# A ring of 188 weight tiles in place of 132, its room taken from the samples' state rows

## The edit

`RING` goes from 132 to 188 tiles, `NLOADSEM` from 24 to 30, `LEAD` from 72 to 110; `SLAG` stays at 56. Several ranks in `RANK` get other numbers, so the order changes on every engine. The ring takes 56 x 256 = 14336 bytes more a partition. STF shrinks to the prompt's 2 rows (cleared by a memset on POOL instead of loaded) and a buffer SF holds the samples' rows of one FFN layer: SP loads it before the layer (`sfin`), stores it after (`sfout`), and loads the next only then. STP shrinks to the prompt's 15 rows; the samples' pooling rows come in by 8 loads (`spin`), once lane 2 has done its last down product of layer 1, into places of IN[2] and JUNK that are free then and one small buffer, and go out by 8 stores (`spout`), each after its chunk. `cvout`, `pfout` and these have places of their own in SP's list. New waits: `phin` for all 8 loads, the products of lane 2 in layer 2 and the final norms for the 8 stores. The arithmetic is the same.

```diff
-RING = 132
-NLOADSEM = 24
-LEAD = 72
+RING = 188
+NLOADSEM = 30
+LEAD = 110
 SLAG = 56
...
-RANK = {"stat": 0, "rsq": 2.5, "nrm": 2, "y": 3.5, "res": 0.5, "acc": 3, "lastacc": 1, "sq": 4, "lastsq": 1, "vcp": 1,
-        "gmul": 1.5, "aid": 2, "amul": 2.5, "head": 4.5, "taps": 4, "silu": 4.5, "umul": 3.5, "vsq": 2, "vsum": 2, "vrs": 3,
-        "vn": 0.5, "sb": 2, "bmul": 0, "lastres": 0, "zhi": 0, "zlo": 2, "pool": 4, "phin": 1.5, "phout": 5, "xin": 0,
-        "yst": 0, "mm": 3, "ogrp": 3, "bv": 3, "bs": 3, "cg": 3, "pz": 3, "py": 3}
+RANK = {"stat": 1, "rsq": 1.5, "nrm": 2, "y": 4, "res": 0.5, "acc": 3, "lastacc": 2.5, "sq": 2, "lastsq": 5, "vcp": 3.5,
+        "gmul": 3, "aid": 2.5, "amul": 3.5, "head": 4.5, "taps": 2.5, "silu": 0, "umul": 2, "vsq": 2, "vsum": 3, "vrs": 0.5,
+        "vn": 4, "sb": 1.5, "bmul": 0, "lastres": 3, "zhi": 4, "zlo": 3, "pool": 4.5, "phin": 4.5, "phout": 5, "xin": 0,
+        "yst": 0, "mm": 3, "ogrp": 3, "bv": 3, "bs": 4, "cg": 3, "pz": 3, "py": 1.5, "sfin": 0, "sfout": 0,
+        "pfout": 0, "spin": 0, "spout": 0, "cvout": 0}
...
+                if c == 0:
+                    done = [self.by["ogrp", 0, 1, "dn", KC - 1, 2, 15]] + [p for p in self.pieces if p.kind == "vsq"]
+                    spin = [self.add("spin", (x,), "sp", 0.45, lands=3.0, after=done, signals=("d_stp",), c=x, t=2, done=done)
+                            for x in range(KC)]
+                    spout = []
+                hin = self.add("phin", (pi, t, c), "act", 0.2, after=[self.by["stat", pi, name, t]] + spin, takes="hf", signals=("phin",), pi=pi, t=t, c=c)
                 us = 1.0 + 0.35 * (c // 2 + 1)
                 p = self.add("pool", (pi, t, c), "dve", us, after=[rs, hin, before], signals=("nrm",),
                              key3=key, pi=pi, t=t, c=c, goff=goff)
-                self.add("phout", (pi, t, c), "act", 0.2, after=[p], gives=hin, signals=("phout",), pi=pi, t=t, c=c)
+                out1 = self.add("phout", (pi, t, c), "act", 0.2, after=[p], gives=hin, signals=("phout",), pi=pi, t=t, c=c)
+                self.add("spout", (c,), "sp", 0.45, lands=3.0, after=[out1], signals=("d_op",), c=c, t=2, kept=out1)
...
+                if t == 2 and m == 0:
+                    halo = self.add("sfin", (i,), "sp", 0.45, lands=3.0, after=[self.by["sfout", i - 1]] if i else [],
+                                    signals=("d_sf",), i=i, t=2)
+                    if i == 0:
+                        halo.ready = 50.0
+                    rows = [self.by["spout", c] for c in range(KC)] if i == 2 else []
+                v = self.add("head", key, "act", self.cost(t, 1.6, 1.0), after=[gg, kept, halo if t == 2 else None], takes="gt", gives=gg,
                              signals=("hin", "idn", "hout"), t=t, i=i, m=m, pi=pi)
                 self.by[("hout",) + key] = v
+                if m == MC - 1 and t == 2:
+                    self.add("sfout", (i,), "sp", 0.45, lands=3.0, after=[v], signals=("d_sfo",), i=i, t=2, kept=v)
+                if m == MC - 1 and (pi, t) == (1, 1):
+                    self.add("pfout", (i,), "sp", 0.45, lands=3.0, after=[v], signals=("d_of",), i=i, t=1, kept=v)
...
-                mul = self.add("umul", key, "dve", self.cost(t, 0.7, 0.3), after=[silu, ga], gives=(ga, v),
+                mul = self.add("umul", key, "dve", self.cost(t, 0.7, 0.3), after=[silu, ga] + (rows if t == 2 else []), gives=(ga, v),
...
+            if nt == 8:
+                self.add("cvout", (), "sp", 0.45, lands=3.0, after=[vn], signals=("d_cv",), t=2)
+            if pi == 1:
+                vsq.after.append(self.by["nrm", 0, f"m{DEPTH}", 1, KC - 1])
...
-        STF = sb("STF", (128, DEPTH, MC, 34))
-        STP = sb("STP", (128, KC, 255))
+        STF = sb("STF", (128, DEPTH, MC, 2))
+        SF = sb("SF", (128, MC, 32))
+        STP = sb("STP", (128, KC, 15))
+        SROW7 = sb("SROW7", (128, 240))
...
+        def pool_rows(c):
+
+
+            if c == 7:
+                a = SROW7[:, :]
+            elif c > 4:
+                a = JUNK[:, :, :].rearrange("p x f -> p (x f)")[:, (c - 5) * 480:(c - 4) * 480].bitcast(F32)
+            else:
+                a = IN[2][:, c * 480:(c + 1) * 480].bitcast(F32)
+            return a
...
+                    if d["where"] == "y":
+                        w.wait_ge("d_op", 16 * KC)
...
-                    w.wait_ge("d_stp", 16)
+                    w.wait_ge("d_stp", 16 * KC)
                     e.copy(out=HFS[d["place"]][:, :, 0:15],
-                           in_=STP[:, c, 15:255].rearrange("p (s t) -> p s t", t=15)).then_inc(S["phin"], 1)
+                           in_=pool_rows(c).rearrange("p (s t) -> p s t", t=15)).then_inc(S["phin"], 1)
...
+                    if (t, d["i"]) == (2, 2):
+                        w.wait_ge("d_op", 16 * KC)
...
+            e.memset(STF[:, :, :, :], 0.0)
...
-                e.dma_start(out=STP[:, :, :], in_=st_p[:, :, :]).then_inc(S["d_stp"], 16)
-                w.wait_ge("vn", O.count("vn", "vn", 0, 8))
-                e.dma_start(out=o_cv[:, :], in_=VNF[:, :]).then_inc(S["d_cv"], 16)
...
+                if p.kind == "sfin":
+                    if d["i"] == 0:
+                        w.wait_ge("w17", 16)
+                    else:
+                        w.wait_ge("d_sfo", 16 * d["i"])
+                    e.dma_start(out=SF[:, :, :], in_=st_f[:, d["i"], :, 2:34]).then_inc(S["d_sf"], 16)
+                    continue
+                if p.kind == "sfout":
+                    w.wait_ge("hout", of(d["kept"], "hout"))
+                    e.dma_start(out=o_f[:, d["i"], :, 2:34], in_=SF[:, :, :]).then_inc(S["d_sfo"], 16)
+                    continue
+                if p.kind == "pfout":
+                    w.wait_ge("hout", of(d["kept"], "hout"))
+                    e.dma_start(out=o_f[:, d["i"], :, 0:2], in_=STF[:, d["i"], :, :]).then_inc(S["d_of"], 16)
...
+                if p.kind == "spin":
+                    w.wait_ge("grp", of(d["done"][0], "grp"))
+                    w.wait_ge("vsq", max(of(q, "vsq") for q in d["done"][1:]))
+                    e.dma_start(out=pool_rows(d["c"]), in_=st_p[:, d["c"], 15:255]).then_inc(S["d_stp"], 16)
+                    continue
+                if p.kind == "spout":
+                    w.wait_ge("phout", of(d["kept"], "phout"))
+                    e.dma_start(out=o_p[:, d["c"], 15:255], in_=pool_rows(d["c"])).then_inc(S["d_op"], 16)
```

More of the change, by code:

```diff
@@ L228, in norm @@
             if where == "pool":
-                hin = self.add("phin", (pi, t, c), "act", 0.2, after=[self.by["stat", pi, name, t]], takes="hf", signals=("phin",), pi=pi, t=t, c=c)
+                if c == 0:
[4 more added lines that the diff above has]
+                hin = self.add("phin", (pi, t, c), "act", 0.2, after=[self.by["stat", pi, name, t]] + spin, takes="hf", signals=("phin",), pi=pi, t=t, c=c)
                 us = 1.0 + 0.35 * (c // 2 + 1)
@@ L730, in kept_before @@
             q = by.get(("hout", pi, d["i"], conv, d["m"], t))
-            w.wait_ge("d_sta" if conv == "ain" else "d_stf", 16)
+            if conv == "ain":
+                w.wait_ge("d_sta", 16)
+            elif d["t"] == 2:
+                w.wait_ge("d_sf", 16 * (d["i"] + 1))
+            else:
+                w.wait_ge("const", 1)
             if q is not None:
@@ L974, in act_program @@
                     w.wait_ge("nrm", O.count("nrm", "pool", *p.key))
-                    e.copy(out=STP[:, c, 15:255].rearrange("p (s t) -> p s t", t=15),
+                    w.wait_ge("phin", O.count("phin", "phin", *p.key))
+                    e.copy(out=pool_rows(c).rearrange("p (s t) -> p s t", t=15),
                            in_=HFS[r][:, :, 8:23]).then_inc(S["phout"], 1)
@@ L1246, in constants @@
             def constants(w):
-                w.wait_ge("w17", 16)
-                e.dma_start(out=STF[:, :, :, :], in_=st_f[:, :, :, :]).then_inc(S["d_stf"], 16)
                 w.wait_ge("w23", 16)
```

26 lines of the change are left out of this document (17 added, 9 removed).

## The program it belongs to

```python
def pool_mixer(h, prev, start_pos, w_group, scale):
    xp = jnp.concatenate([prev, h], axis=1)
    # per group of 256 channels: mean over a window of 2, 4, 8 or 16 rows
    ...
    return y * scale, xp[:, -POOL_STATE:]

def conv_ffn(h, prev, w_up, w_conv, b_conv, w_down):
    g, a = jnp.split(h @ w_up, 2, axis=-1)
    gc, new_prev = causal_dwconv3(g, prev, w_conv)
    return (jax.nn.silu(gc + b_conv) * a) @ w_down, new_prev

for i in range(DEPTH):
    h = rmsnorm(x, g_mix[i])
    ...                      # mixer by i % 3
    x = x + y
    h = rmsnorm(x, g_ffn[i])
    y, st = conv_ffn(h, ffn_prev[i], f_w_up[i], f_conv[i], f_conv_b[i], f_w_down[i])
    x = x + y
```

## The kernel as it stood

| what | us |
|---|---|
| median of 3 runs | 2778.35 |
| fastest | 2777.75 |
| profiled execution, its time | 2777.13 |
| its span, slowest core | 2775.6 |
| spans of the 8 cores | 2759.1 to 2775.6 |
| TensorE busy | 2690.8 (97%) |
| VectorE busy | 1667.7 (60%) |
| ScalarE busy | 1260.3 (45%) |
| mean granted TensorE clock | 0.988 |
| weight stream, share of the 16 DMA engines | 44.2% |

### Profiler output for the unedited kernel

One profiled execution on the slowest core, in us unless ns is written; L12 is line 12 of the kernel. 1 busy time (PEld: TensorE's weight loads), 2 busy tenths in 40 slices (PEclk: granted clock), 3 DMA queues, 4 the chain that ended last, 5 costly groups with the idle time before them and its releaser, 6 DMA issues.

```text
span 2775.6 us, 46546 instructions; the slowest of 8 cores (2759.1 to 2775.6 us)
## 1 busy us (share of the span) xinstructions
PE 2690.8 (97%) x14954; PEld 1315.0 (47%) x14954; DVE 1667.7 (60%) x2778; ACT 1260.3 (45%) x3159; POOL 387.2 (14%) x755
## 2 busy tenths in 40 slices
...
DMA packets 116075, 213.99 MB, mean 77 GB/s; under 512 B 13440, under 2 KB 32000, under 8 KB 115072
## 3 DMA queue, kind: packets, MB, share of 16 engines
q0 software_dynamic: 102240, 185.64, 44.2%
q1 hardware_dynamic: 13600, 25.38, 2.8%
...
HBM read 384.27 MB, written 12.29 MB: 143 GB/s over the span
## 4 chain that ended last, share of the span: by engine, by line
PE 92%; DMA 3%; DVE 3%; issue 1%; ACT 1%; SPq 0%; POOL 0%; DVEq 0%; ACTq 0%; POOLq 0%
PE PS L759 59%; PE PS L770 29%; PE PS L792 2%; DMA WR<-wstream 1%; DVE H L1051 1%; DMA X<-xT 1%; PE PS L821 1%; DMA POOLSC<-xT 0%; DVE X L1089 0%; ACT L885 0%; SPq L1290 0%; PE PS L785 0%; DMA X<-xsT 0%; PE PS L801 0%; PE PS L783 0%
## 5 line engine op out<-in xcount | busy, mean ns | idle before, releaser
L759 PE MATMUL PS<-H,WR 128*128 128x512 bf16 (+1 forms) x9280 | 1761.5, 349 | 28.1 <-DMA WR<-wstream 12.8
L759 PEld LDWEIGHTS PS<-H,WR 128*128 128x128 bf16 x9280 | 831.5, 98 | 917.9 <-issue 67.0
L770 PE MATMUL PS<-IN,WR 128*128 128x512 bf16 (+1 forms) x4480 | 849.4, 347 | 0.6 <-DVE IN L1162 0.6
L1179 POOL DMA_DIRECT2D WR<-wstream x710 | 375.0, 531 | 2311.5 <-PE PS L759 1466.4
L770 PEld LDWEIGHTS PS<-IN,WR 128*128 128x128 bf16 x4480 | 401.4, 98 | 424.1 <-issue 1.8
L1015 DVE SCALAR_TENSOR_TENSOR T<-G,PV,T 128x512 f32<-128x512 f32 (+1 forms) x520 | 347.6, 668 | 300.8 <-ACT T L905 275.3
L1018 DVE SCALAR_TENSOR_TENSOR T<-G,PV,T 128x512 f32<-128x512 f32 (+1 forms) x520 | 349.4, 672 | 56.3 <-DVE T L1015 2.7
L904 ACT COPY G<-PS 128x512 f32<-128x512 f32 (+1 forms) x440 | 230.3, 523 | 326.4 <-PE PS L759 325.8
L1087 DVE TENSOR_TENSOR X<-PS,X 128x512 f32<-128x512 f32 (+1 forms) x264 | 159.0, 604 | 317.0 <-PE PS L770 310.6
L1127 DVE TENSOR_TENSOR IN<-PS,T 128x512 bf16<-128x512 f32 (+1 forms) x440 | 266.2, 607 | 134.5 <-PE PS L759 92.4
L912 ACT ACTIVATE T<-T 128x512 f32<-128x512 f32 (+1 forms) x440 | 250.3, 570 | 199.9 <-DVE T L1018 196.9
(11 more groups left out here) (110 smaller groups left out, 809.1 us busy)
## 6 DMA issues: line engine op xcount, KB each, us to landing
WR<-wstream POOLq DMA_DIRECT2D x576, 256.0 KB, 4.1
WR<-wstream POOLq DMA_DIRECT2D x128, 224.0 KB, 3.6
yT<-X SPq DMA_DIRECT2D x32, 256.0 KB, 2.2
X<-xT SPq DMA_DIRECT2D x16, 256.0 KB, 7.2
...
IN<-xT SPq DMA_DIRECT2D x14, 256.0 KB, 8.6
...
o_f<-STF SPq DMA_DIRECT2D x1, 1496.0 KB, 10.0
```

What stands on the lines that cost most here:

```text
L759: ins = e.matmul(PS[:, d["place"], 0:n], lhsT=wv[:, k, :], rhs=H[:, k, t0:t0 + n], start=k == 0, stop=k == KC - 1)
L770: ins = e.matmul(PS[:, d["first"].info["place"], 0:n], lhsT=wv[:, k - d["lo"], :], rhs=INNER[t][:, k, :], start=k == 0, stop=k == d["nk"] - 1)
L1179: e.dma_start(out=WR[:, lo:lo + a].rearrange("p (a b) -> p a b", a=2), in_=wstream[:, src:src + a].rearrange("p (a b) -> p a b", a=2)).the ...
```

## A guess before measuring

TensorE was taken as the bound, with 72.6 us of idle and cold time at places A to H winnable by order. Terms -1 -11 -6.5 -7 -11 -9 = -45.5 from 2777.1 gave 2731 us, range 2715 to 2757.

## On the chip

New time over old: 0.9865, so faster.

| | before | changed |
|---|---|---|
| median of all runs of the comparison | 2780.14 | 2746.77 |
| profiled execution | 2777.13 | 2737.31 |
| its span | 2775.6 | 2735.7 |
| TensorE busy | 2690.8 | 2672.4 |

The ratio is 0.9865, 95% interval 0.9835 to 0.9894: faster by 1.35%, which is within 2%. The predicted 2731 is 6 us under the profiled execution and 16 under the median; both lie in the range of 2715 to 2757.

The account below looks back on a forecast made before the run.

Parts of the forecast that it names:

- A, C, E: First, second and fourth FFN: more cover behind lane 1's ones matmuls leaves 0.5 us each, -11 us.
- B, G: Spatial gate in pass 0 and pass 1: the larger ring makes late weights eligible earlier, -6.5 us.
- H: Second pooling layer: VectorE no longer the bound, 2.2 us idle and 1.2 cold stay, -9 us.
- D: First pooling layer: L821's gaps go, 12 us idle and 20 us in all stay, -7 us.
- its parts: First pooling layer, idle: lane 1's step into the FFN 5 us, late weights about 4, `spin` loads 2.5 to 3.
- F: Between the passes: more cover for x chunks, 2 us left for VectorE's final normalisations, -11 us.
- Start: Up to 92.5 us: seven more early loads save a weight gap, -1; lane 2's x chunks sharing engines, 0 to +3.
- End: From 2748 us: same list, and the state stores that stood there are over before it, 0 us.
- Rival 4: State rows choke the weight stream over twelve transfers; gain gone at 119 ns a row, 2792 us at 125; chance 0.03.
- Rival 1: Everything covered goes, the first pooling layer falls to 12 us too: -60, 2717 us; chance 0.22.
- rival 2: Old gaps halve and the first pooling layer stays: -21, 2756 us; chance 0.19.
- rival 3: Larger ring, but nothing comes of it; some places give 10 us, others take some back: 2772 us; chance 0.03.

Follow-up runs that it names:

- e2: Kernel before plus the new state-row handling and new ranks, with ring 132, 24 semaphores and lead 72 as before: 2800.7 us, ratio 1.0084.
- e3: Changed kernel with the old ranks, ring 188 and lead 110 kept: 2759.6 and 2762.2 us, and one of 2784.8; ratio 0.9969.
- e4: Changed kernel with LEAD 72 in place of 110, ring kept at 188: 2777.6 and 2780.1 us.
- e11: Changed kernel with the ring of before (132 tiles, 24 semaphores), lead 110 and new ranks kept: 2870.7 us.
- e7: Changed kernel with `phin` of the first two chunks moved behind two heads of lane 0 on ACT: 2733.2 us, ratio 0.9847.
- e6: Changed kernel with weight loads from the seventeenth on held until lane 2's last x chunk has landed: 2730.8 to 2735.4 us, ratio 0.9846.
- e1: Kernel before with only the new handling of the samples' state rows (ring 132, lead 72, old ranks): 2783.6 us in one comparable execution.

## Afterwards

### Why the prediction was nearly right

The forecast sum was -45.5; between the two profiled executions it is 2777.1 - 2737.3 = -39.8. By its steps:

- **A, C, E, -11**: right, small by 1.6: idle + cold of 12.6 went to nothing, where 0.5 each was to be left. It named two things, more cover behind lane 1's ones matmuls and earlier normalisations of lane 2, and counted the first; e2, e3, e4 and e11 show that both count.
- **B, G, -6.5**: right; -6.3 by idle + cold, the late weights are gone. e4, with the room and the old lead, has 5 of it.
- **H, -9**: right; 12.4 to 4.0 is -8.4. VectorE is busy 73.1 of 94.0 us, 78%.
- **D, -7, 20 left**: right (idle + cold 27.3 to 19.1), and its parts too: 4.3 idle for 5, late weights 4.1 for 4, `spin` 3.4 for 2.5 to 3, of which e7 shows 2.2 as `spin`'s and 1.2 as something else's. That 14 to 15 us would do on other cores was not foreseen: on cores 3 and 5 the same weights are late by about 1 us.
- **F, -11, 2 left**: size right (3.3 left, -10), cause of the rest wrong, so the size of the rest is luck. It said that final normalisations would remain and that no wait of ones matmuls for x would; the 3.31 us are exactly such a wait, behind a chunk that took 16.32 us, where 12.99 was taken as the most.
- **Start, -1, with lane 2's chunks "between 0 and +3" put at nothing**: this step failed. It is +4.3 by idle + cold and +5 as a mean loss. The mechanism stood in the text as a bound and got no term; e6 prices it at 2.7 by the start and 3.1 by the mean over dies, the top of that bound. The rest (the first norm 0.9 us later, weights at 39 us) varies between executions and stays open. In e3 the start is 7 us worse than before, 4.2 of it behind this chunk.
- **End, 0**: +0.8 as a mean loss, +0.7 in e1 with the rows alone. The last eight normalisations now end at 2731.9 and the span at 2735.7, 3.8 us later; by the earlier trace rows it was 2.6. What makes the last stores land later wasn't tried.
- **Rival 4** did not come, and the 91 ns a row were too much. SP's queue holds 6.7% of 16 x 2735.7 us for 50352 packets; before 2.8% of 16 x 2775.6 for 13600: 1689 us for 36752 more, 46 ns a small row. The other kernels with the same transfers have 4.9 to 6.6% there, so 46 is the most and e11's 27 the least. A transfer of 2816 rows so holds the engines for 4.8 to 8.1 us in place of 16. The estimate of 8.7 that the prediction worked out by the Trainium skill (DMA: Bandwidth & Descriptors, Specifications) is a little above this. The transfers are slow to land all the same. DMA issues of the changed kernel (count, KB each, median us to landing), and its last normalisations, for the end:

```profile
SF<-st_f SPq DMA_DIRECT2D x4, 352.0 KB, 14.1
o_f<-SF SPq DMA_DIRECT2D x4, 352.0 KB, 22.0
```

```profile
2726.53 5.39 DVE L1094 SCALAR_TENSOR_TENSOR X<-X,PV,JUNK 128x512 f32<-128x512 f32 x8 [2.85 <-ACT JUNK L929]
```

Rival 1 was right in A, C and E, and rival 2 nowhere; rival 3's "nothing comes of the larger ring" is true of e4, the ring without the lead.
